# A four-layer model and a second block on one core: first loads in another order, eight norm weights turned apart, the other parameters turned in mid round

## The chip, the cores and the metric

The kernel runs on one NeuronCore of a Trainium2 chip. The metric is the device time of one execution in microseconds (us); lower is better. Engines are named PE (TensorE, matrix products), PEld (its weight loads), ACT (ScalarE), DVE (VectorE), POOL (GpSimd) and SP (SyncE, which here only issues transfers).

## What is computed

Two blocks, all in float32, with 256 tokens of 1024 features. The first block has four layers. Each is: norm, a mixer, norm and add, norm, a gated feed-forward with a short convolution, norm and add. The mixers are dilated attention (layers 0 and 3), a short convolution (1) and a conformer convolution (2).

```python
def rms_norm(x, g):
    xf = x.astype(jnp.float32)
    y = xf * lax.rsqrt(jnp.mean(xf * xf, axis=-1, keepdims=True) + EPS_RMS)
    return (y * g.astype(jnp.float32)).astype(x.dtype)

h = x
for i in range(DEPTH):
    a = rms_norm(h, mix_norm_pre[i])
    if kind == 0:
        m = dilated_attention_mixer(a, positions, attn_w_qkv[j], attn_w_o[j])
...
    h = h + rms_norm(m, mix_norm_post[i])
    f = conv_ffn(rms_norm(h, ffn_norm_pre[i]), ffn_w_in[i], ffn_w_conv[i], ffn_w_out[i])
    h = h + rms_norm(f, ffn_norm_post[i])
```

The attention mixer starts with `qkv = a @ w_qkv` and turns the first 16 of each head's 64 query and key features by angles: positions times eight frequencies, then cosine and sine. The second block adds 16 meta tokens and has a feed-forward, a mixer of two attentions (one uses a scalar `lam` from four short vectors) and another feed-forward. Only the head of the program, the first norm and the first rounds of `qkv`, is changed.

## The kernel before, in words

**Split products.** Each weight matrix streams from DRAM in slabs of 1 MB: 128 partitions x 8 chunks of the contraction (k) x 256 columns. A slab lands in `raw`, one of two slots. ACT copies it in a rounded format to `w_hi` (`split_hi`, L1123), DVE subtracts to get the rest `w_lo` (`split_lo`, L1508), and that releases the slot for SP's next load (semaphore `lo_ready`, `load`, L1054). The activations are split alike, into `a_hi` (ACT, L1163) and `a_lo` (DVE, L1546). A product is three matmuls: hi x hi, lo x hi, hi x lo (`mm3`, L2065 to L2067).

**Rounds.** A phase of kind "qk" has 12 rounds. A round is two slabs, and four output tiles of 128 columns by 256 tokens, in PSUM banks 0 to 3; each tile is 24 matmuls. Tiles 0 and 1 use the first slab, 2 and 3 the second. DVE takes each tile out of PSUM and rotates it (`rope`, L1560 to L1565), which needs the tables `rope_tab` (L1704, L1705), and these need the row of 1/rms of all tokens (`rpre`).

**The first round** differs, since the norm is folded into it. PE turns the tokens chunk by chunk into features by tokens (transposes with `ident`, L2095), ACT multiplies by the norm's weight for that chunk and rounds (`a_hi`), DVE makes `a_lo`. PE does for each k four matmuls as soon as `a_hi` is there (L2149, L2150) and two more when `a_lo` is (L2154), so tiles 0 and 1 grow side by side. The four groups k = 1 to 4 are each followed by the two transposes of chunk k + 3. The 1/rms is found beside this: DVE takes moments of the tokens (L1593, four times), combines them (L1598, L1603), ACT takes the root (L1169), DVE inverts it and spreads it on a diagonal (L1614, L1617), and PE makes a row of it (L2183, between tiles 2 and 3), which ACT copies (L1182).

**The head of the program.** Every engine runs its own instructions in their written order and waits on semaphores. All the small parameters, the norms' weights among them, come as 25 small transfers into `p_stage`, issued one third each by SP, ACT and POOL (`load_params`, L1008). PE turns them (eight transposes, L2056), ACT copies them out as `par` (L1108). DVE makes the arguments of sine and cosine (L1471 to L1483), ACT the sines (L1111, L1112), DVE the tables (L1487 to L1490). A product with `ones` (L2062) and an exponential (L1114) give `lam`. Only behind all this do ACT and DVE split the first two slabs, and PE turn the tokens. SP issues `ident`, the tokens `x` (into `res`), the constants, the positions, the parameters, and then the first two slabs.

The engines' streams are written out by hand, so nothing but that order and the semaphores sets when a thing runs.

## Time and profile before

| | us |
|---|---|
| median of 3 runs | 2232.04 |
| lowest, highest | 2229.54, 2234.45 |
| the profiled execution | 2237.26 |
| its span, first to last instruction | 2235.4 |
| PE busy in it | 2173.1 (97%) |
| DVE busy | 1507.9 (67%) |
| ACT busy | 1013.0 (45%) |
| POOL busy | 472.7 (21%) |
| moved from and to DRAM | 350.27 MB, 157 GB/s |

The span leaves out about 1.9 us around it (2237.26 - 2235.4). The shares are means over the whole program. The stretch that the change touches is the first 45 us or so, and has to be read from the trace of that stretch.

### The profile page before, as it was taken

The page shows a single profiled execution, that of the slowest core. Times are in us where ns is not written, and L with a number is a line of the kernel's source. Part 1 is how long each engine was busy: PE and PEld are TensorE (multiplying, and loading weights), DVE is VectorE, ACT ScalarE, POOL GpSimd, SP SyncE. Part 2 cuts the span into 40 slices and gives each one's busy share as a digit, 9 for nine tenths or more (in the row PEclk, how much of TensorE's full clock was granted, in tenths as well). Part 3 has the DMA queues.
Part 4 walks back from the last instruction along what each step waited for, and adds up shares of the span by engine and source line. Part 5 has one row for each costly group of instructions (what it writes and reads, how often), then busy time and mean ns, then how long its engine had stood idle before and what let it go on. Part 6 is the DMA issues. An engine that isn't in the chain of part 4 may idle for free.

```text
span 2235.4 us, 43447 instructions
## 1 busy us (share of the span) xinstructions
PE 2173.1 (97%) x16284; PEld 2000.7 (89%) x16307; DVE 1507.9 (67%) x2452; ACT 1013.0 (45%) x1363; POOL 472.7 (21%) x510
## 2 busy tenths in 40 slices
PE   6999999999999999999999999999999999989999
PEld 5998779989999888799899977899799999769999
DVE  6884768857688667588588748788465555645553
ACT  4334555544455442555443345555443343444442
POOL 2220004510135233044122200155023100100330
PEclk9999999999999999999999999999999999889999
DMA  5555225555645644155555551355645545104554
GB/s 167 181 183 188 75 82 188 187 194 180 206 151 187 203 148 141 48 188 188 193 174 184 180 182 38 123 188 187 200 149 171 176 162 179 38 1 150 181 184 143
DMA packets 299894, 350.27 MB, mean 157 GB/s; under 512 B 7494, under 2 KB 254940, under 8 KB 299804
## 3 DMA queue, kind: packets, MB, share of 16 engines
q1 hardware_dynamic: 298082, 347.07, 46.8%
q10 hardware_dynamic: 1466, 1.80, 0.2%
q8 instruction: 59, 0.97, 0.2%
q14 instruction: 31, 0.25, 0.0%
q0 software_dynamic: 256, 0.17, 0.0%
HBM read 346.34 MB, written 2.68 MB: 156 GB/s over the span
## 4 chain that ended last, share of the span: by engine, by line
PE 90%; DVE 3%; ACT 3%; DMA 1%; issue 1%; SPq 0%; ACTq 0%; DVEq 0%
PE ps L2065 25%; PE ps L2067 25%; PE ps L2066 25%; PE ps L2417 2%; PE ps L2388 1%; PE ps L2364 1%; PE ps L2375 1%; ACT w_hi L1123 1%; DVE w_lo L1508 1%; PE ps L2154 1%; PE ps L2149 1%; PE ps L2150 1%; PE ps L950 1%; DMA raw<-in_ffn_w_in_dram 1%; DMA raw<-in_cc_w_pw_dram 1%
## 5 line engine op out<-in xcount | busy, mean ns | idle before, releaser
L1508 DVE TENSOR_TENSOR w_lo<-raw,w_hi 128x2048 fp32r<-128x2048 f32 (+3 forms) x312 | 700.8, 2247 | 464.3 <-ACT w_hi L1123 464.2
L2065 PE MATMUL ps<-a_hi,w_hi 128*128 128x256 f32 (+1 forms) x3176 | 897.3, 283 | 4.1 <-DVE w_lo L1508 2.1
L2067 PE MATMUL ps<-a_hi,w_lo 128*128 128x256 f32 (+1 forms) x3176 | 896.6, 282 | 0.0
L2066 PE MATMUL ps<-a_lo,w_hi 128*128 128x256 f32 (+1 forms) x3176 | 896.6, 282 | 0.0
L1123 ACT CAST w_hi<-raw 128x2048 fp32r<-128x2048 f32 (+2 forms) x320 | 591.8, 1850 | 564.1 <-PE ps L2067 539.8
L2065 PEld LDWEIGHTS ps<-a_hi,w_hi 128*128 128x128 f32 x3176 | 599.7, 189 | 6.7 <-issue 3.2
L2067 PEld LDWEIGHTS ps<-a_hi,w_lo 128*128 128x128 f32 x3176 | 600.5, 189 | 0.0
L2066 PEld LDWEIGHTS ps<-a_lo,w_hi 128*128 128x128 f32 x3176 | 597.0, 188 | 0.1
L1988 POOL TENSOR_TENSOR hs<-sg,cv 128x256 f32<-128x256 f32 x88 | 65.4, 744 | 680.4 <-DVE cv L1824 680.4
L1995 POOL CAST hid_hi<-hs 128x256 f32 (+3 forms) x132 | 135.9, 1030 | 323.8 <-DVE hs L1870 309.6
L2067 PE MATMUL ps<-w_hi,hid_lo 128*128 128x512 f32 x480 | 189.7, 395 | 0.0
L2065 PE MATMUL ps<-w_hi,hid_hi 128*128 128x512 f32 x480 | 189.0, 394 | 0.3 <-issue 0.3
L2066 PE MATMUL ps<-w_lo,hid_hi 128*128 128x512 f32 x480 | 188.8, 393 | 0.0
L1305 ACT ACTIVATE cv<-ps,par 128x256 f32<-128x256 f32 x176 | 82.2, 475 | 209.0 <-DVE ps L1553 204.9
L1824 DVE SCALAR_TENSOR_TENSOR cv<-ps,par,cv 128x255 f32<-128x255 f32 (+1 forms) x352 | 152.2, 478 | 25.9 <-ACT cv L1305 22.4
L1997 POOL TENSOR_TENSOR hid_lo<-hs,hid_hi 128x256 f32 (+3 forms) x132 | 139.2, 1054 | 22.0 <-POOL hid_hi L1995 21.0
L2027 POOL TENSOR_TENSOR qk<-rope_cos,rope_sin 128x256 f32 x96 | 79.1, 824 | 282.6 <-DVE rope_sin L1565 282.6
L1553 DVE TENSOR_TENSOR ps<-ps,rpre 128x256 f32<-128x256 f32 (+1 forms) x244 | 103.3, 430 | 36.0 <-PE ps L2067 29.5
L2065 PE MATMUL ps<-hid_hi,w_hi 128*128 128x256 f32 (+1 forms) x416 | 119.1, 286 | 1.1 <-DVE hid_lo L821 1.1
L2067 PE MATMUL ps<-hid_hi,w_lo 128*128 128x256 f32 (+1 forms) x416 | 118.9, 286 | 0.0
L2066 PE MATMUL ps<-hid_lo,w_hi 128*128 128x256 f32 (+1 forms) x416 | 118.6, 285 | 0.0
L2065 PEld LDWEIGHTS ps<-w_hi,hid_hi 128*128 128x128 f32 x480 | 90.7, 189 | 20.9 <-issue 0.8
(326 smaller groups left out, 2748.8 us busy)
## 6 DMA issues: line engine op xcount, KB each, us to landing
raw<-in_ffn_w_in_dram SPq DMA_DIRECT2D x88, 1024.0 KB, 5.0
raw<-in_attn_w_qkv_dram SPq DMA_DIRECT2D x72, 1024.0 KB, 4.9
raw<-in_ffn_w_out_dram SPq DMA_DIRECT2D x32, 1024.0 KB, 5.0
raw<-in_ffn_w_gate_dram SPq DMA_DIRECT2D x22, 1024.0 KB, 5.1
raw<-in_ffn_w_up_dram SPq DMA_DIRECT2D x22, 1024.0 KB, 5.1
raw<-in_ffn_w_down_dram SPq DMA_DIRECT2D x16, 896.0 KB, 4.6
raw<-in_sc_w_in_dram SPq DMA_DIRECT2D x12, 1024.0 KB, 5.1
raw<-in_ffn_w_out_dram SPq DMA_DIRECT2D x16, 768.0 KB, 4.3
```

Source lines behind the costliest of these rows:

```text
L1123: act.copy(o, src).then_inc(hi_ready, 1)
L1305: act.activation(cv[:, j, :], ps[:, j, 0:SEQ], ACT.Copy, scale=g).then_inc(tap_ready, 1)
L1508: dve.tensor_tensor(o, src, hi.bitcast(F32), ALU.subtract).then_inc(lo_ready, 1)
L1553: dve.tensor_tensor(tile, tile, rpre[:, 0:w], ALU.mult).then_inc(scaled, 1)
L1824: return dve.scalar_tensor_tensor(out=cv[:, j, back:SEQ], in0=ps[:, j, 0:SEQ - back], scalar=g, in1=cv[:, j, back:SEQ], op0=ALU.mult, op1= ...
L1988: pool.tensor_tensor(hs[:, j, 0:w], sg[:, j, 0:w], cv[:, 2 + j, :], ALU.mult).then_inc(hid_mul, 1)
L1995: pool.tensor_copy(hi, hs[:, j, 0:w]).then_inc(hid_hi_ready, 1)
L1997: pool.tensor_tensor(lo, hs[:, j, 0:w], hi.bitcast(F32), ALU.subtract).then_inc(hid_ready, 1)
L2027: pool.tensor_tensor(o, rope_cos[:, j, :], rope_sin[:, j, :], ALU.add).then_inc(rope_ready, 1)
L2065: pe.matmul(o, wh, xh, start=start, stop=False)
L2066: pe.matmul(o, wh, xl, start=False, stop=False)
L2067: return pe.matmul(o, wl, xh, start=False, stop=stop)
```

## The change

- SP's order of loads: `ident`, the first half of the first slab (k = 0 to 3, own semaphore `raw_first`), the two halves of `x`, the second half of the slab, the second slab; then the four vectors of `lam`, the parameters, the mask, the block constant.
- The eight weights of the first norm come by a transfer of their own (ACT's queue) into `gain0_stage`, are turned apart by one small transpose, and are copied to `gain0`. ACT issues only this, the positions and the frequencies; the parameters are now shared between SP and POOL.
- PE runs 6 matmuls of 512 columns on constants ahead of that transpose and 10 behind it; nothing reads their results, and the bank is written anew later.
- The first slab is split in two halves: ACT and DVE split half 0 early, half 1 behind the second chunk of activations. PE waits for the second half ahead of k = 4 only.
- The second slab is split behind the eight chunks, on ACT and on DVE.
- DVE does the arguments of sine and cosine around the first half's split; sines and tables come behind the second slab.
- The eight transposes of the parameters and the product for `lam` move on PE between tile 2 and tile 3 of the first round (`turn_params`); ACT copies them behind the third slab's rounding (`first_params`), and makes `identb` and `maskb` behind the row (`first_casts`).
- `fold`, `gq8`, `sub08` and `lam` move on DVE to the start of the phase "v".

The diff, cut:

```diff
@@ sync
-            for t in range(2):
-                sp.dma_start(h_tok[:, t, :], xv[:, t, :]).then_inc(x_landed, 16)
-            cst = A["const"]
-            sp.dma_start(blk64[:], cst[:, C_BLK:C_BLK + P]).then_inc(const_landed, 16)
-            sp.dma_start(freq, cst[:, C_FREQ:C_FREQ + 2]).then_inc(const_landed, 16)
-            sp.dma_start(mask_f[:], cst[:, C_MASK:C_MASK + 1024]).then_inc(const_landed, 16)
-            sp.dma_start(pos_i[:], A["positions"].to_broadcast([P, SEQ])).then_inc(pos_landed, 16)
+            first, w0 = slab_view(raw, streams[0], 0, 0), streams[0].src(0, 0)
+            sp.dma_start(first[:, 0:4, :], w0[:, 0:4, :]).then_inc(raw_first, 16)
+            for t in range(2):
+                sp.dma_start(h_tok[:, t, :], xv[:, t, :]).then_inc(x_landed, 16)
+            sp.dma_start(first[:, 4:, :], w0[:, 4:, :]).then_inc(raw_landed[0], 16)
+            sp.dma_start(slab_view(raw, streams[0], 1, 1), streams[0].src(0, 1)).then_inc(raw_landed[1], 16)
...
@@ scalar
-            load_params(act, 1, par_landed)
...
+            act.dma_start(gain0_stage[:], g0[0:KD, :]).then_inc(ident_landed, 16)
+            act.dma_start(pos_i[:], A["positions"].to_broadcast([P, SEQ])).then_inc(pos_landed, 16)
+            act.dma_start(freq, A["const"][:, C_FREQ:C_FREQ + 2]).then_inc(pos_landed, 16)
+            act.wait_ge(par_turned, 1)
+            act.copy(gain0[:], ps[:, 0, 0:KD]).then_inc(par_ready, 1)
...
-            split_hi(streams[0], 0, 0)
-            split_hi(streams[0], 0, 1)
-            act.wait_ge(par_ready, 2)
+            act.wait_ge(raw_first, 16)
+            act.copy(first[0][:, 0:4, :], first[1][:, 0:4, :]).then_inc(hi_half, 1)
+            act.wait_ge(par_ready, 1)
...
+                        if not n and k == 1:
+                            act.wait_ge(raw_landed[0], 16)
+                            act.copy(first[0][:, 4:, :], first[1][:, 4:, :]).then_inc(hi_ready, 1)
+                    if not n:
+                        split_hi(ph.dense, 0, 1)
+                        first_tables()
...
@@ tensor
+            warm_up(6)
+            pe.wait_ge(ident_landed, 32)
+            pe.transpose(ps[:, 0, 0:KD], gain0_stage[:], ident[0:KD, 0:KD]).then_inc(par_turned, 1)
+            warm_up(10)
...
                     tile(None, 2)
+                    if not n:
+                        turn_params()
                     if tok:
                         spread_row()
                     tile(None, 3)
```

On PE the head of the program stood like this (a `ps` is PSUM, `res` holds the tokens):

```order
L2056 MATMUL ps<-ident,p_stage 128x128 [waits par_landed_pool,par_landed,ident_landed]
L2056 MATMUL ps<-ident,p_stage 128x128 x6
L2056 MATMUL ps<-ident,p_stage 128x39
L2062 MATMUL ps<-small,ones 128x2 [waits lprod_ready,start_set,par_ready]
L2095 MATMUL ps<-ident,res 128x128 [waits x_landed,lam_exp]
L2095 MATMUL ps<-ident,res 128x128 x7
L2149 MATMUL ps<-a_hi,w_hi 128x256 [waits drained_a,ahi_ready,lo_ready]
```

Now the parameters are gone from it, and the products that nobody reads (L2114) stand in their place:

```order
L2114 MATMUL ps<-maskb,identb 128x512 [waits start_set]
L2114 MATMUL ps<-maskb,identb 128x512 x5
L2118 MATMUL ps<-ident,gain_stage 128x8 [waits ident_landed]
L2114 MATMUL ps<-maskb,identb 128x512 x10
L2165 MATMUL ps<-ident,res 128x128 [waits x_landed]
L2165 MATMUL ps<-ident,res 128x128 x7
L2225 MATMUL ps<-a_hi,w_hi 128x256 [waits drained_a,ahi_ready,par_ready,lo_half]
```

The tokens' transposes wait for `x` alone, and the first product for a half slab.

On DVE, from the sine arguments' end to the first round's moments, before:

```order
L1492 TENSOR_SCALAR small<-par 128x1 [waits par_ready]
L1493 TENSOR_SCALAR small<-par 128x1
L1495 SCALAR_TENSOR_TENSOR small<-small 128x1 [waits lam_exp]
L1508 TENSOR_TENSOR w_lo<-raw,w_hi 128x2048 [waits hi_ready,lam_ready]
L1508 TENSOR_TENSOR w_lo<-raw,w_hi 128x2048 [waits hi_ready]
L1546 SCALAR_TENSOR_TENSOR a_lo<-ps,par,a_hi 128x256 [waits ahi_ready,x_landed]
L1593 BN_STATS hstat<-res 128x6
```

and now (L1500 is the last of the first four steps on the angles, L1505 to L1512 the rest of them):

```order
L1500 TENSOR_SCALAR trig_93<-trig_93 128x256 [waits chain]
L1542 TENSOR_TENSOR w_lo<-raw,w_hi 128x1024 [waits hi_half,chain]
...
L1512 TENSOR_SCALAR trig_96<-trig_96 128x256
L1596 SCALAR_TENSOR_TENSOR a_lo<-ps,gain,a_hi 128x256 [waits ahi_ready,x_landed]
L1596 SCALAR_TENSOR_TENSOR a_lo<-ps,gain,a_hi 128x256 [waits ahi_ready]
L1542 TENSOR_TENSOR w_lo<-raw,w_hi 128x1024 [waits hi_ready]
L1596 SCALAR_TENSOR_TENSOR a_lo<-ps,gain,a_hi 128x256 [waits ahi_ready] x4
L1641 BN_STATS hstat<-res 128x6
...
L1557 TENSOR_TENSOR w_lo<-raw,w_hi 128x2048 [waits hi_ready]
L1682 TENSOR_TENSOR small<-small 64x2 [waits lam_landed]
L1641 BN_STATS hstat<-res 128x6
```

The slab's halves stand among the angles and the chunks, the second slab behind the chunks, and one of the four moments behind that.

## Rows read from the trace of the kernel before

**Rows 1.** The page: PE's busy time, share of the span and instructions.
```profile
PE 2173.1 (97%) x16284; PEld 2000.7 (89%) x16307; DVE 1507.9 (67%) x2452; ACT 1013.0 (45%) x1363; POOL 472.7 (21%) x510
```

**Rows 2.** Busy time by stretch: us, each engine's busy time (count), clock, DMA share, GB/s.
```profile
13.00:23.60 10.60, 4.54 (x18) 3.61 (x18) 6.10 (x18) 9.29 (x13) 0.00 (x0) 1.00 0.55 182
55.00:100.00 45.00, 45.00 (x383) 45.00 (x382) 36.34 (x86) 14.86 (x9) 11.86 (x16) 1.00 0.55 182
```

**Rows 3.** Who waited for whom, 0 to 60 us: us in total, times, longest.
```profile
PE ps L2056 <- DMA p_stage<-in_a_k_norm_dram: 13.3, 1, 13.3
...
PE ps L2149 <- DVE w_lo L1508: 2.2, 1, 2.2
...
PE ps L2065 <- DVE rope_cos L1561: 1.9, 1, 1.9
...
PE ps L2154 <- DVE a_lo L1546: 1.4, 1, 1.4
```

**Rows 4.** Timeline: end of the moments to round two (start, duration, engine, line, operation).
```profile
33.57 0.35 DVE L1603 SCALAR_TENSOR_TENSOR hstat<-hstat 128x1 f32<-128x1 f32 x2
...
35.86 1.89 ACT L1123 CAST w_hi<-raw 128x2048 fp32r<-128x2048 f32 x1
...
37.77 2.29 DVE L1508 TENSOR_TENSOR w_lo<-raw,w_hi 128x2048 fp32r<-128x2048 f32 x1 [2.62 <-ACT w_hi L1123]
...
42.34 0.35 PE L2065 MATMUL ps<-a_hi,w_hi 128*128 128x256 f32 x1 [1.86 <-DVE rope_cos L1561]
```

**Rows 5.** Transfers issued in 0 to 60 us: count, KB each, median us to landing.
```profile
res<-in_x_dram SPq DMA_DIRECT2D x2, 512.0 KB, 5.6
...
p_stage<-in_ffn_w_conv_dram POOLq DMA_DIRECT2D x1, 64.0 KB, 5.6
```

**Rows 6.** The tile `res`: issues of its loads, and how long they took to land.
```profile
L1019 SPq DMA_DIRECT2D res<-in_x_dram x2: 421/422/424, 1.2 to 1.7; - x2
...
DMA to landing us min/median/max: 5.0/5.6/6.2
```

**Rows 7.** Busy time of one stretch of 1 us; the last column is GB/s.
```profile
8.00:9.00 1.00, 0.00 (x0) 0.00 (x0) 0.00 (x0) 0.00 (x0) 0.00 (x0) 1.00 1.03 340
```

**Rows 8.** Timeline of DVE: the angles and the first two slabs' rests.
```profile
11.21 0.29 DVE L1471 CAST trig<-pos_i 128x256 f32<-128x256 int32 x1 [7.85 <-DMA pos_i<-in_positions_dram]
...
12.58 1.35 DVE L1476 SCALAR_TENSOR_TENSOR trig<-trig,trig 128x256 f32<-128x256 f32 x3
...
15.29 0.29 DVE L1483 TENSOR_SCALAR trig<-trig 128x256 f32<-128x256 f32 x1
...
21.26 4.49 DVE L1508 TENSOR_TENSOR w_lo<-raw,w_hi 128x2048 fp32r<-128x2048 f32 x2 [1.70 <-ACT w_hi L1123]
```

**Rows 9.** Groups by line and shape, 0 to 43 us: count, busy us, mean ns.
```profile
L1546 DVE SCALAR_TENSOR_TENSOR a_lo<-ps,par,a_hi 128x256 fp32r<-128x256 f32 x8 | 3.8, 475 | 1.8 <-ACT a_hi L1163 1.8
L1593 DVE BATCH_NORM_STATS2 hstat<-res 128x6 f32<-128x512 f32 x4 | 2.7, 682 | 0.0
...
L1163 ACT ACTIVATE a_hi<-ps,par 128x256 fp32r<-128x256 f32 x8 | 3.5, 478 | 6.5 <-PE ps L2095 6.5
```

**Rows 10.** Timeline of PE in the first round: products of 256 columns, early and late.
```profile
27.23 0.41 PE L2149 MATMUL ps<-a_hi,w_hi 128*128 128x256 f32 x1
27.44 0.41 PE L2150 MATMUL ps<-a_hi,w_lo 128*128 128x256 f32 x1
...
30.52 0.28 PE L2149 MATMUL ps<-a_hi,w_hi 128*128 128x256 f32 x1
30.64 0.28 PE L2150 MATMUL ps<-a_hi,w_lo 128*128 128x256 f32 x1
```

**Rows 11.** Busy time by stretch; the granted clock is third from the end.
```profile
2000.00:2010.00 10.00, 7.52 (x26) 5.69 (x26) 0.58 (x2) 1.46 (x5) 0.00 (x0) 0.50 0.01 2
2010.00:2020.00 10.00, 8.94 (x52) 8.65 (x53) 3.01 (x3) 3.54 (x4) 0.00 (x0) 0.65 0.15 48
```

**Rows 12.** Timeline of DVE at the start of the phase "v".
```profile
170.22 2.29 DVE L1508 TENSOR_TENSOR w_lo<-raw,w_hi 128x2048 fp32r<-128x2048 f32 x1 [1.41 <-ACT w_hi L1123]
```

More of the change, by code:

```diff
@@ L1048, in _, with load @@
                                  ).then_inc(hot_landed, 16)
-                def load(i, j, first=False):
+                def load(i, j):
                     src = ph.src(i, j)
-                    if not first:
-                        sp.wait_ge(lo_ready, i * ph.spb + (ph.slab(j) - 1))
+                    sp.wait_ge(lo_ready, i * ph.spb + (ph.slab(j) - 1))
                     sp.dma_start(slab_view(raw, ph, j, ph.slot(j)), src).then_inc(raw_landed[ph.slot(j)], 16)
@@ L1082, in _ @@
                 if ph.s0 == 0:
-                    for j in range(2):
-                        load(0, j, first=True)
                     lo = 1
@@ L1180, in _ @@
                         split_hi(ph.dense, 1, 0)
+                        first_params()
                     act.wait_ge(row_done, B["tok"] + 1)
                     act.copy(rpre[:, 0:w], ps[:, 7, 0:w]).then_inc(row_ready, 1)
+                    if not ph.dense.off:
+                        first_casts()
                 elif ph.kind == "prenorm":
@@ L1499, in split_lo, with first_low @@
+            first = [slab_view(t, streams[0], 0, 0) for t in (w_lo, raw, w_hi)]
+            def first_low(ready, count, half):
+                o, src, hi = (t[:, 4 * half:4 * half + 4, :] for t in first)
+                dve.wait_ge(ready, count)
+                dve.tensor_tensor(o, src, hi.bitcast(F32), ALU.subtract).then_inc((lo_half, lo_ready)[half], 1)
+            first_angles()
+            first_low(hi_half, 1, 0)
+            first_rests()
             def split_lo(ph, i, j):
@@ L1675, in _ @@
                 elif ph.kind == "v":
+                    if not ph.no:
+                        first_small()
                     def body(i, is_last):
@@ L2145, in _ @@
                     for k in range(KD):
+                        if not n and k == 4:
+                            slab_split(ph, 0, 0)
                         pe.wait_ge(ahi_ready, KD * n + k + 1)
@@ L2219, in _ @@
                 elif ph.kind == "v":
+                    if not ph.no:
+                        pe.wait_ge(par_ready, 3)
+                        pe.wait_ge(lam_exp, 1)
                     with pe.Fori(0, ph.n) as i:
```

175 lines of the change are left out of this document (101 added, 74 removed).

## The prediction

> **What bounds the kernel now.** The page comes first: PE is busy 97% of the span [rows 1], so time can come only from the places where PE stands still or runs slowly. The table of stretches shows where one is: from 13 to 23.6 us PE is busy 4.54 of 10.6 us, and by 55 us it is busy without a break [rows 2]. The list of waits names what lies ahead of that: 13.3 us on the last parameter's landing [rows 3]. Behind it the timeline has the angles on DVE from 11.21 us and the two slabs' rests at 21.26 us, 4.49 us for both [rows 8]; DVE cannot begin them earlier because the angles, the tables and lam stand ahead. The end of the head is the start of round two, 42.34 us, where PE had waited 1.86 us for DVE's rotation [rows 3, 4]. From there PE runs full and every load is two slots ahead, so I count what the change moves at 42.34 us as moved for the whole program, one to one.
>
> The chain into 42.34 starts at the end of the moments: the last combination ends at 33.57 + 0.35 = 33.92; then come ACT's root and a table load, the third slab's rounding (35.86), its rest (37.77), the tables and the first rotation, and PE at 42.34 [rows 4]. That is **8.42 us from the moments' end to round two**. Durations below without a group are single operations of this same timeline. Nothing in this chain is taken away by the change, so the question becomes when the moments end.
>
> **Step 1, the loads.** The first 512 KB piece of x stood second in SP's queue, issued at 1.2 us; the two pieces took 5.0 and 6.2 us [rows 6]. I take 5.0 for the first, landing at 6.2, and 6.2 for the second, issued at 1.7, landing at 7.9. The half slab now has the first one's place and size: it lands at **6.2** (if it has less company from the other queues, 5.0). x has 524 KB more ahead of it: at 340 GB/s [rows 7] that is 1.5 us, so x lands at **9.4**. The slab's second half follows at 10.9, the second slab at about 14.0.
>
> **Step 2, DVE's first part.** The positions and frequencies are issued on ACT's queue by about 2.4 us. No row shows that queue's landings. Small transfers on POOL's queue took 5.6 us [rows 5], which gives 8.0 at the late end; ident took 2.1 by the wait that it ended, which gives 4.5 at the early end. I take 6.0, in the middle, since x's company is as in the POOL row but POOL prepares its transfers itself. The first four steps on the angles took 12.58 - 11.21 = 1.37 us [rows 8]: done at 7.4. ACT rounds the half slab in half of 1.89 us [rows 4], 6.2 to 7.2. DVE's rest of it is a quarter of 4.49, 1.1 us: to 8.5. The remaining angles took from 12.58 to 15.29 + 0.29 = 15.58, 3.0 us [rows 8]: to **11.5**. Meanwhile PE turns the tokens from 9.4, and ACT has the first chunk at 9.4 + 0.5 + 0.48 [rows 9] = 10.4. So DVE, not the tokens, sets the first a_lo.
>
> **Step 3, the eight chunks.** Between 11.5 and the second slab's rest DVE has eight a_lo at 0.475 (3.8 us), three moments at 0.68 (2.0) [rows 9] and the second half's rest, 1.1: 6.9, with starts in between 7.1 us, so **18.6**. PE's own need for a chunk is six products at 0.12 us [rows 10] and two transposes, 0.95 us, for k = 1 to 4, less than DVE's stretch around the second half's rest; ACT is through with the second slab at about 18.1 (last chunk 16.2, and 1.89). Both are hidden by little, under 1 us.
>
> **Step 4, the second slab and the moments' end.** The rest of the second slab is half of 4.49, 2.2 us: 20.8. Here PE stands still for some 2 us, a wait that the change adds: tile 2 begins at 20.8. Then the lam product (0.15), the fourth moment (0.68) and the combinations: in the trace before they ran from 33.26 to 33.92, 0.7. The moments end at **22.3**.
>
> **Step 5, behind it.** The 8.42 us stay if nothing new enters. Three things are new. DVE's tables (1.1 us) come behind the moments, in a stretch where DVE would wait for the third slab's rounding (2.62 us idle [rows 4]): nothing. On ACT the parameters' copies and the exponential, some 1.6 us in all, stand ahead of the row, while DVE does the third slab's 2.2 us: hidden by about 0.2 us, the tightest cover here; if it is gone, each tenth costs a tenth. On PE eight transposes and the lam product, about 1.3 us at full pace, lie between tiles 2 and 3: tile 2 ends at 20.8 + 24 x 0.118 = 23.6, tile 3 at 28.0, against 22.3 + 8.4 = 30.7 for round two. Hidden by 2.7 us. Later edits: the mask's casts on ACT (1.35 us) fall where ACT waits on PE; five small DVE operations at the start of "v" (about 0.9 us) have 1.41 us of idle time to fall in [rows 12]. The halving of the slab adds one instruction each on ACT and DVE, below 0.1 us. The 16 unread products run before x lands, six from about 1.4 us at 0.43 us each, ten behind the small transpose; at half rate throughout they end at 8.3 if ident and the weights are there at 4, at 10.6 if the weights land as late as 6.2. The late end costs 1.2 us of the tokens' start, of which 1.1 are covered by DVE's angles.
>
> **The sum.** 33.92 - 22.3 = **11.6 us less**. Against the profiled execution that is 2237.26 - 11.6 = 2225.7; that execution stands 5.2 us above the median of the three runs, so for the median 2232.04 - 11.6 = 2220.4, and I say **2220.5 us**. Least and most by unknown terms: positions early, 1.0 more (then the tokens bind); positions at 8.0, 2.0 less; x 1 us later than DVE's 11.5 would need, 1 less; row's cover gone, 0.5 less.
>
> **The clock.** PE's products of 256 columns started 0.21 us apart at 27.23 and 0.12 apart at 30.52 [rows 10]: 256 columns at 1.2 GHz and, nearly, at 2.4 GHz. It had done two bursts with holes of 2.2 and 1.4 us [rows 3], and rose after working from 26.2 us on without a break. So the first chunks ran at half rate, and the unread products are to have the clock up beforehand. Even at half rate PE was not the last link before 26 us. So in my sum the higher clock buys nothing by itself; it keeps PE hidden behind DVE in step 3.
>
> The Trainium skill (TensorE: Matmul & The Clock Gate, "HAM oscillation — how this bites in real kernels") says that waits between bursts can send the array back to half rate each time. This speaks against the gain, since the change has such waits. The trace has the fall too, as the next part says.
>
> **Rivals.**
>
> A. **The clock falls again in the holes.** The unread products end at 7 to 8.3 us, x lands at 9.4, PE works about half of the time until 11.5, and stands 2 us ahead of tile 2. For it: late in the program PE lost the clock between 2000 and 2010 us, 0.50 granted, and had 0.65 of it in the next ten, after holes of 1 to 1.6 us among short work [rows 11]. Against it: behind the hole of 1.9 us that ends at 42.34 [rows 3] the next products are 0.11 to 0.12 us apart in the timeline. Price: at half rate throughout, the chunks cost PE 4 x 1.77 + 4 x 1.28 = 12.2 us in place of DVE's 7.1, so 5.1; tile 2 and the parameters' transposes cost 2.3 + 1.0, of which about 1.7 is covered: 6.7 at most. If only part of it is slow, 2 to 3. Time 2223.3 likely, 2227.1 at worst.
>
> B. **Loads later than reckoned.** ACT's queue shares the 16 engines with 3 MB of SP's. Positions at 8 us and x at 11: a_lo starts near 13.5. Time 2222.5 to 2224. For it: the 5.6 us of POOL's small transfers and 7.3 us for the positions before; against it: those stood behind x, and these don't.
>
> C. **Slower, by a wait in mid round.** PE now stands between tiles 2 and 3 until all 25 parameters and the four lam vectors are there, and tile 3, the row and round two are queued behind. SP issues its 13 parameters behind 3.1 MB of slabs and tokens. Needed at 23.6 us; covered until about 26. Slower only from a landing at 26 + 11.6 = 38 us. Before, the last parameter landed at 13.3; two slabs more at 340 GB/s are 6.2 us, some 17 at most. Each us past 26 costs one; at 45 us the time would be 2239. Little speaks for it.
>
> D. **The change moves the head only**, and round two still starts near 42: if DVE's chain had some other last link, such as the sines' table loads on ACT ahead of the root. They are 1.28 us each; the sines end about 20, the root's table 21.3, needed at 22.3. Covered by 1 us; with it gone 1 us less gain, not all.
>
> **How the numbers follow.** Forecast as summed 0.60, A 0.25, B 0.11, C 0.02, D or a smaller miss of that kind 0.02. The forecast's own range is 2217 to 2222.5: the terms give 10 to 12.6 us, and the median of a few runs moves by up to 2.5 us, as the three shown do. Widened to take in A's likely part and B, the range is 2216.5 to 2225.5. A measurement of this kernel can tell about 0.2%, 4.5 us, from no change. The forecast's 11.5 us is 0.52%; A at its worst leaves 4.9 us, still just over; half of that worst corner, D and unforeseen covers give 0.06 for the same; C and its like 0.02 for slower. Faster: 0.92.
>
> **What the next profile would show.** Right: the first product that is read near 10 to 11 us, tile 2 near 21, round two's first product near 30.7 with PE waiting for the rotation, and the rest shifted by the same amount. Step 2 is wrong if DVE's angles start much off 6.0; step 3 if DVE waits for a_hi between chunks, or products of 256 columns are 0.21 us apart behind 11 us (rival A); step 5 if the tables wait for the row, or PE waits for a parameter between tiles 2 and 3 (rival C). The prediction as a whole is wrong if round two starts later than 35 us, or if the shift at 42 us is not the shift at the end.

## The result, and the profile after

| | before | after |
|---|---|---|
| median | 2234.45 (11 runs, 2229.54 to 2240.09) | 2228.16 (11 runs, 2225.38 to 2233.23) |
| the profiled execution, its span | 2237.26, 2235.4 | 2230.04, 2228.2 |
| moments' end | 33.92 | 27.98 |
| round two's first product | 42.34 | 36.21 |

The ratio is 0.997, 95% interval 0.9961 to 0.9979: 6.3 us faster. The forecast was 11.5 us less and 2220.5 us, in a range up to 2225.5. The direction was right, the size about half, and the time is outside the range. 2.4 us of the 7.7 that it is too low are the baseline: the kernel before has 2234.45 as the median of 11 runs, where the three shown first gave 2232.04. The other 5.2 us are the prediction's own: with the right baseline its range would have reached to 2227.9, and the time is outside that too. Of the kernels further down, e2 had one of its seven executions at 7419.3 us, which is left out of its median.

The span is 7.2 us shorter and round two starts 6.13 us earlier (42.34 - 36.21). So the head carries most of it. The rest, 1.1 us, lies behind round two. That long part took between 2187.3 and 2195.6 us in the thirteen profiled executions of this document, so 1.1 us there says nothing. So the question is why round two starts at 36.2 and not at 30.7.

The timeline of the changed kernel answers to [rows 4, 8, 9]. Its columns are start and duration in us, the engine, line and operation, and in brackets how long the engine stood and what released it.

```profile
7.97 1.04 ACT L1162 CAST w_hi<-raw 128x1024 fp32r<-128x1024 f32 x1 [3.23 <-DMA raw<-in_attn_w_qkv_dram]
...
10.43 0.29 DVE L1497 CAST trig<-pos_i 128x256 f32<-128x256 int32 x1 [8.54 <-DMA small<-in_const_dram]
...
11.77 1.17 PE L2165 MATMUL ps<-ident,res 128*128 128x128 f32 x8 [4.31 <-DMA res<-in_x_dram]
...
13.47 0.41 PE L2226 MATMUL ps<-a_hi,w_lo 128*128 128x256 f32 x1
...
13.68 0.41 PE L2225 MATMUL ps<-a_hi,w_hi 128*128 128x256 f32 x1
...
15.84 0.87 DVE L1596 SCALAR_TENSOR_TENSOR a_lo<-ps,gain,a_hi 128x256 fp32r<-128x256 f32 x2
...
19.42 0.48 DVE L1596 SCALAR_TENSOR_TENSOR a_lo<-ps,gain,a_hi 128x256 fp32r<-128x256 f32 x1 [0.79 <-ACT a_hi L1179]
...
24.32 2.29 DVE L1557 TENSOR_TENSOR w_lo<-raw,w_hi 128x2048 fp32r<-128x2048 f32 x1 [0.59 <-ACT w_hi L1138]
...
26.67 0.58 PE L2136 MATMUL ps<-a_hi,w_hi 128*128 128x256 f32 x1 [2.58 <-DVE w_lo L1557]
...
27.63 0.35 DVE L1651 SCALAR_TENSOR_TENSOR hstat<-hstat 128x1 f32<-128x1 f32 x2
```

Three things are late at once. The half slab is rounded from 7.97 us (forecast 6.2), the positions and frequencies let DVE start at 10.43 (forecast 6.0), and x is turned from 11.77 (forecast 9.4). DVE's stretch from there to the first a_lo is 5.41 us (15.84 - 10.43), where the forecast had 5.5. So the first a_lo is 4.3 us late because DVE's start is. Then come 8.48 us to the second slab's rest (24.32 - 15.84), where the forecast had 7.1; DVE waits for a_hi in it, and PE's products are 0.21 us apart at 13.47 and 13.68.

The end of the head shows that the length of step 5 held.

```profile
31.64 2.29 DVE L1557 TENSOR_TENSOR w_lo<-raw,w_hi 128x2048 fp32r<-128x2048 f32 x1 [2.08 <-ACT w_hi L1138]
...
32.96 0.37 ACT L1205 COPY rpre<-ps 128x256 f32<-128x256 f32 x1 [0.26 <-PE ps L2259]
...
36.21 0.35 PE L2136 MATMUL ps<-a_hi,w_hi 128*128 128x256 f32 x1 [0.45 <-DVE rope_cos L1611]
```

From the moments' end to round two are 8.23 us (36.21 - 27.98), before 8.42. The row is done at 33.33 (32.96 + 0.37), 0.6 us before the third slab's rest at 33.93. PE waits there for the rotation, and for no parameter, but only 0.45 us; the prediction had it ready 2.7 us ahead. Tile 2, from 26.67 us on, ran at half rate:

```profile
27.00:30.00 3.00, 3.00 (x16) 3.00 (x16) 2.43 (x12) 2.58 (x5) 0.00 (x0) 0.55 0.64 207
```

The granted clock, third number from the end, is 0.55 there.

The list of DMA issues of the changed kernel, first 35 us (size each, median us from issue to landing), stands against [rows 5, 6]:

```profile
raw<-in_attn_w_qkv_dram SPq DMA_DIRECT2D x2, 512.0 KB, 8.6
res<-in_x_dram SPq DMA_DIRECT2D x2, 512.0 KB, 8.5
...
pos_i<-in_positions_dram ACTq DMA_DIRECT2D x1, 128.0 KB, 5.7
...
small<-in_const_dram ACTq DMA_DIRECT2D x1, 1.0 KB, 8.6
```

The positions took 5.7 us from 1.38. The later of the two to land was the transfer of the frequencies, 1 KB in all, issued at 1.79 behind them on the same queue: it took 8.6 us. The table of stretches shows what the big transfers met meanwhile (the last number of a row is GB/s, the one before it the DMA engines' busy share, before that the granted clock). First the changed kernel, then the kernel before.

```profile
3.00:4.00 1.00, 1.00 (x4) 0.15 (x2) 0.00 (x0) 0.55 (x1) 1.00 (x3) 1.00 0.62 165
4.00:5.00 1.00, 1.00 (x4) 0.43 (x4) 0.00 (x0) 0.17 (x1) 1.00 (x3) 1.00 0.66 160
5.00:6.00 1.00, 1.00 (x5) 0.33 (x4) 0.00 (x0) 0.00 (x0) 1.00 (x3) 1.00 0.71 208
6.00:7.00 1.00, 1.00 (x6) 0.49 (x5) 0.00 (x0) 0.00 (x0) 1.00 (x3) 1.00 1.03 380
```

```profile
4.00:5.00 1.00, 0.00 (x0) 0.00 (x0) 0.00 (x0) 0.00 (x0) 1.00 (x3) 1.00 1.00 388
...
9.00:10.00 1.00, 0.00 (x0) 0.00 (x0) 0.00 (x0) 0.00 (x0) 0.00 (x0) 1.00 0.82 166
```

From 3 to 6 us all transfers together move 0.53 MB. At some 387 GB/s, as before from 4 to 6 us, it would be 1.16 MB. Not all of the 0.63 MB missing is owed to the positions, as the rate was low from 3 to 4 us in the kernel before too (162 GB/s). The kernel e9 below, which has no such load, moved 0.99 MB in these 3 us. Against it 0.46 MB are missing, or 1.2 us at that rate, of the 1.8 us that the half slab and 2.4 that x came late. The kernel before has a low second as well, 166 GB/s from 9 to 10 us, near the landing of its positions at 11.1 us (3.8 + 7.3). Small parameter loads ran there too, so that row alone proves nothing, but the prediction did not ask about it.

The clock, in the same view of the changed kernel:

```profile
12.00:14.00 2.00, 1.85 (x12) 1.54 (x10) 1.93 (x4) 1.58 (x3) 0.00 (x0) 0.66 1.11 337
14.00:18.00 4.00, 1.93 (x9) 1.64 (x9) 3.86 (x10) 0.94 (x3) 0.00 (x0) 0.50 0.52 110
18.00:20.00 2.00, 2.00 (x14) 2.00 (x13) 1.12 (x3) 0.47 (x1) 0.00 (x0) 0.63 0.90 279
20.00:24.00 4.00, 4.00 (x36) 3.88 (x34) 3.05 (x6) 2.93 (x4) 0.00 (x0) 1.00 0.74 250
```

PE had stood for 4.31 us before x. The eight transposes behind that are still quick, 1.17 us; the products from 13.3 us on are not, and PE stands again for 2.1 us from 14.3 on. Between 14 and 18 us it is granted 0.50, the 1.2 GHz level, and it is back at 1.00 only from 20 us. The Trainium skill (TensorE: Matmul & The Clock Gate, "HAM oscillation — how this bites in real kernels") has it that waits for transfers between bursts put the array back to the slow rate; here the trace agrees, with these 0.50.

### The profile page after: what moved, and what is told of

It is laid out like the page before. It is cut to its first block, busy times and chain, and to the rows that moved or that the text cites. A ratio compares the mean times of both kernels' runs of the same rounds, so it can differ in the third digit from the quotient of the medians.

```text
span 2228.2 us, 43510 instructions
## 1 busy us (share of the span) xinstructions
PE 2176.5 (98%) x16324; PEld 1999.6 (90%) x16324; DVE 1507.0 (68%) x2455; ACT 1011.1 (45%) x1364; POOL 475.0 (21%) x514
## 4 chain that ended last, share of the span: by engine, by line
PE 90%; DVE 4%; ACT 3%; DMA 2%; issue 1%; ACTq 0%; SPq 0%; DVEq 0%
PE ps L2136 25%; PE ps L2138 25%; PE ps L2137 25%; PE ps L2498 2%; PE ps L2469 1%; PE ps L2445 1%; PE ps L2456 1%; ACT w_hi L1138 1%; DVE w_lo L1557 1%; PE ps L2230 1%; PE ps L2225 1%; PE ps L2226 1%; PE ps L953 1%; DMA raw<-in_ffn_w_in_dram 1%; DMA raw<-in_sc_w_in_dram 1%
## 5 line engine op out<-in xcount | busy, mean ns | idle before, releaser
L1557 DVE TENSOR_TENSOR w_lo<-raw,w_hi 128x2048 fp32r<-128x2048 f32 (+4 forms) x311 | 697.6, 2243 | 463.2 <-ACT w_hi L1138 463.1
L1138 ACT CAST w_hi<-raw 128x2048 fp32r<-128x2048 f32 (+3 forms) x319 | 589.9, 1849 | 562.6 <-PE ps L2138 528.2
L2137 PEld LDWEIGHTS ps<-w_lo,hid_hi 128*128 128x128 f32 x480 | 90.4, 188 | 21.1
```

Source lines behind the costliest of these rows:

```text
L1138: act.copy(o, src).then_inc(hi_ready, 1)
L1557: dve.tensor_tensor(o, src, hi.bitcast(F32), ALU.subtract).then_inc(lo_ready, 1)
L2137: pe.matmul(o, wh, xl, start=False, stop=False)
```

## The experiments

The theory was: the head is one chain, the landing of what DVE's angles need, DVE's 5.4 us, the eight chunks, the rest; the loads are late because the positions, one row of 1 KB read into all 128 partitions, slow all transfers while they run, and the frequencies are queued behind them. The rivals were: the clock (PE at half rate in the chunks) is what costs; x or the half slab is the bound; DVE has too much work, whatever lands; the gain comes from another part of the change than the parameters' move.

Each row of the table is one kernel: where DVE takes the positions, where ACT starts on the half slab, where PE turns x, the first a_lo, the second slab's rest, the moments' end and round two, in us of its own profiled execution; then the median, and its ratio to the kernel before on the same chip with the 95% interval. The column x is when PE turns the tokens, which can be later than their landing.

| kernel | positions | half slab | x | a_lo | rest | moments | round two | median | ratio |
|---|---|---|---|---|---|---|---|---|---|
| before | 11.21 | - | 19.43 | 25.67 | 21.26 (both) | 33.92 | 42.34 | 2234.45 | 1 |
| after | 10.43 | 7.97 | 11.77 | 15.84 | 24.32 | 27.98 | 36.21 | 2228.16 | 0.9970 [0.9961, 0.9979] |
| e1 | 8.75 | 5.54 | 10.92 | 14.17 | 22.95 | 26.61 | 34.85 | 2225.32 | 0.9964 [0.9950, 0.9978] |
| e2 | 10.42 | 8.10 | 11.87 | 15.83 | 24.50 | 28.16 | 36.40 | 2227.65 | 0.9967 [0.9955, 0.9979] |
| e3 | 9.47 | 7.81 | 11.43 | 14.88 | 22.27 | 25.93 | 34.17 | 2225.61 | 0.9964 [0.9952, 0.9976] |
| e4 | 9.05 | 11.31 | 8.86 | 16.50 | 25.83 | 29.49 | 37.73 | 2229.12 | 0.9981 [0.9970, 0.9992] |
| e5 | 10.07 | 5.47 | 8.62 | 15.49 | 24.84 | 28.50 | 36.73 | 2230.77 | 0.9979 [0.9966, 0.9992] |
| e6 | 10.43 (POOL) | 8.29 | 11.92 | 13.23 | 21.53 | 25.73 | 35.54 | 2227.30 | 0.9966 [0.9951, 0.9982] |
| e7 | 10.14 | 7.88 | 21.13 | 22.72 | 30.55 | 34.21 | 42.44 | 2236.45 | 1.0002 [0.9986, 1.0019] |
| e8 | 8.62 (POOL) | 5.20 | 10.66 | 11.91 | 20.59 | 24.45 | 33.77 | 2223.28 | 0.9951 [0.9934, 0.9967] |
| e9 | 5.24 | 5.48 | 11.11 | 12.44 | 20.12 | 23.78 | 32.03 | 2222.96 | 0.9943 [0.9929, 0.9958] |
| e11, after again | 10.04 | 7.52 | 11.32 | 15.46 | 24.15 | 27.81 | 36.05 | 2228.94 | 0.9974 [0.9964, 0.9984] |
| e12 | 4.98 | 5.88 | 11.22 | 12.40 | 20.22 | 23.88 | 33.70 | 2223.19 | 0.9942 [0.9927, 0.9956] |

Medians move by a few us between kernels whose heads differ by less; the column for round two is the sharper reading.

### e1: the frequencies ahead of the positions

```diff
-            act.dma_start(pos_i[:], A["positions"].to_broadcast([P, SEQ])).then_inc(pos_landed, 16)
             act.dma_start(freq, A["const"][:, C_FREQ:C_FREQ + 2]).then_inc(pos_landed, 16)
+            act.dma_start(pos_i[:], A["positions"].to_broadcast([P, SEQ])).then_inc(pos_landed, 16)
```

> The changed kernel with one edit: ACT issues the frequencies ahead of the positions. In the changed kernel the frequencies were issued last on ACT's queue and landed at 10.4 us, the positions at 7.1; DVE's angles waited for them, and with them the first half slab's rest and the first a_lo (15.84 us). Theory 1 (the frequencies' landing is the last link): they land below 8.5 us, the angles start at 7 to 8.5, the first a_lo at about 13 to 13.5 (the tokens, turned by 12.4, then bind), the moments end at 25 to 25.7 instead of 27.98, and the time falls by 2 to 3 us against the changed kernel, to about 9 us under the one before. Theory 2 (x's landing at 11.8 us is the last link): the first a_lo stays within 0.3 us. Theory 3 (the clock is what counts): moments' end stays within 0.5 us since the chunks still run at half rate.

The timeline of e1, and a row of its table of stretches:

```profile
5.54 1.05 ACT L1162 CAST w_hi<-raw 128x1024 fp32r<-128x1024 f32 x1 [0.80 <-DMA raw<-in_attn_w_qkv_dram]
...
8.75 0.29 DVE L1497 CAST trig<-pos_i 128x256 f32<-128x256 int32 x1 [6.86 <-DMA pos_i<-in_positions_dram]
```

```profile
6.00:7.00 1.00, 0.95 (x5) 0.22 (x3) 0.00 (x0) 0.59 (x1) 1.00 (x3) 1.00 0.57 158
```

In front, the frequencies take 3.7 us, and the positions are now the last, 6.9 us from their issue. The low rate has moved with them, from 3 to 6 us to 6 to 7 us (158 GB/s; 350 from 4 to 5), and the half slab, no longer caught in it, is there 2.4 us earlier. DVE starts 1.7 us earlier, and so does the first a_lo, at 14.17 where the expectation had 13 to 13.5; round two is 1.4 us earlier.

### e2 and e3: none of the unread products, and 26 in place of the 10

```diff
-            warm_up(6)
+            warm_up(0)
...
-            warm_up(10)
+            warm_up(0)
```

> The changed kernel without its 16 unread products. They end at 7.45 us, PE then stands 4.3 us for x, and the granted clock is 0.50 from 13 to 19 us all the same. Theory 1: nothing is lost, moments' end within 0.3 us of 27.98, time within 1.5 us of the changed kernel. Rival (they do hold the clock up or bring the rise forward): the products of 256 columns go to 0.12 us apart later than 20 us and the moments end 1 us or more later.

```diff
-            warm_up(10)
+            warm_up(26)
```

> The changed kernel with 26 unread products behind the small transpose in place of 10, so that they end near 11 us and the hole ahead of x falls from 4.3 to under 1 us. If the half rate between 13 and 20 us costs what I read from the trace (three waits of DVE for a_hi, 0.8 us each), the products are 0.12 us apart from the first, the stretch from the first a_lo to the second slab's rest shrinks from 8.5 to 7.1 us, and moments' end comes 1 to 1.5 us earlier, near 26.6. If the holes of 2 us behind it bring the clock down anyway, the stretch stays at 8.5. If the unread products run past x's landing, the tokens' transposes start later than 11.8 us by what they overrun.

Without them round two does not move beyond the scatter: 36.40 against 36.21, and 36.05 in a second profile of the changed kernel (e11). The timeline of e2 shows what the 16 products did buy:

```profile
11.87 1.97 PE L2165 MATMUL ps<-ident,res 128*128 128x128 f32 x8 [8.77 <-DMA res<-in_x_dram]
...
14.06 0.41 PE L2225 MATMUL ps<-a_hi,w_hi 128*128 128x256 f32 x1
14.28 0.41 PE L2226 MATMUL ps<-a_hi,w_lo 128*128 128x256 f32 x1
```

x is turned in 1.97 us without them and in 1.17 with them, but the first a_lo stands behind DVE's angles in both, at 15.83 and 15.84. The first chunk's products are 0.21 us apart in both. With 26 in the second place there is no hole ahead of x. The timeline of e3, and its table of stretches:

```profile
12.90 0.28 PE L2226 MATMUL ps<-a_hi,w_lo 128*128 128x256 f32 x1
13.02 0.28 PE L2225 MATMUL ps<-a_hi,w_hi 128*128 128x256 f32 x1
...
14.88 0.87 DVE L1596 SCALAR_TENSOR_TENSOR a_lo<-ps,gain,a_hi 128x256 fp32r<-128x256 f32 x2
...
22.27 2.29 DVE L1557 TENSOR_TENSOR w_lo<-raw,w_hi 128x2048 fp32r<-128x2048 f32 x1 [0.61 <-ACT w_hi L1138]
```

```profile
12.00:14.00 2.00, 1.24 (x9) 0.82 (x7) 1.83 (x6) 1.83 (x4) 0.00 (x0) 1.00 1.11 344
...
24.00:27.00 3.00, 2.39 (x11) 2.39 (x12) 2.90 (x12) 2.57 (x4) 0.00 (x0) 0.54 0.33 97
```

The products are 0.12 us apart and the clock is 1.00, and from the first a_lo to the second slab's rest are 7.39 us, where the changed kernel has 8.48 (8.69 in e11) and the forecast 7.1. So the clock costs **1.1 us** in the chunks, or 1.3 by e11. (PE's wait of 2.0 us for the first a_lo did not bring it down here.) The rest of the 2.0 us by which round two is earlier is DVE's start, 0.96 us earlier in this execution, which the edit doesn't explain (e11, with no edit at all, has it 0.39 earlier). Tile 2 still runs at half rate behind its wait of 2.6 us (0.54 granted from 24 to 27 us), and that costs nothing: DVE's chain covers it.

### e4 and e5: x first, and the positions behind x

```diff
-            sp.dma_start(first[:, 0:4, :], w0[:, 0:4, :]).then_inc(raw_first, 16)
             for t in range(2):
                 sp.dma_start(h_tok[:, t, :], xv[:, t, :]).then_inc(x_landed, 16)
+            sp.dma_start(first[:, 0:4, :], w0[:, 0:4, :]).then_inc(raw_first, 16)
```

> The changed kernel with x issued ahead of the first half slab. x should land near 9.5 us instead of 11.8, the half slab near 10 to 11 instead of 8.0. Theory 1 (the frequencies' landing binds): DVE's angles still start at 10.4, so the first a_lo stays at 15.8 within 0.5, or comes later by up to 1 if the half slab's rounding ends behind 12 us; moments' end within 1 us of 27.98. Theory 2 (x's landing binds): first a_lo and moments' end come 2 us earlier.

```diff
                 sp.dma_start(h_tok[:, t, :], xv[:, t, :]).then_inc(x_landed, 16)
+            sp.dma_start(pos_i[:], A["positions"].to_broadcast([P, SEQ])).then_inc(pos_landed, 16)
...
-            act.dma_start(pos_i[:], A["positions"].to_broadcast([P, SEQ])).then_inc(pos_landed, 16)
```

> The changed kernel with the positions' load (128 partitions that all read the same 1 KB row) issued by SP behind x instead of by ACT at 1.4 us. In the changed kernel all transfers together moved 165, 160 and 208 GB/s from 3 to 6 us; with the frequencies first the dip stood at 6 to 7 us (158), with the positions later. If this one load causes the dip: 300 GB/s or more from 3 to 6 us, the half slab lands near 6 instead of 8.0, x near 9.5 to 10 instead of 11.8, and a dip appears behind x. If the dip comes from something else (the start of the transfers, 1 KB pieces of the slab): no change before 6 us, x lands at 11.5 or later. In either case DVE's angles start late, behind the positions, at 11 us or more, so the first a_lo is not earlier than 15.8 and the total is the same or up to 2 us longer.

With x ahead, PE turns it at 8.86 us, but the half slab is there only at 11.3, PE waits 3.8 us for its rest, the first a_lo is 0.7 us later and round two 1.5 us. x was not the bound. In e5 both big loads are early, 5.47 and 8.62, and the first a_lo is only 0.35 us earlier, since DVE takes the positions at 10.07. So neither big load bounds it alone; what DVE's angles wait for does.

Round two is 0.5 us later in e5 all the same, and the chunks are why: they take 9.35 us (9.33 in e4) in place of 8.48. PE had stood for 3.0 us ahead of its first product and for 2.6 us ahead of the first one that reads a_lo, and is then at half rate for longer: the granted clock is 0.50 from 16 to 20 us and 0.75 from 20 to 22, where the changed kernel is back at 1.00 from 20. So a rise that comes later cost up to 0.9 us more than in the changed kernel. Products of e5, still 0.22 us apart, and its table of stretches:

```profile
18.53 0.41 PE L2226 MATMUL ps<-a_hi,w_lo 128*128 128x256 f32 x1
...
18.75 0.41 PE L2225 MATMUL ps<-a_hi,w_hi 128*128 128x256 f32 x1
```

```profile
4.00:5.00 1.00, 1.00 (x4) 0.43 (x4) 0.00 (x0) 0.17 (x1) 1.00 (x3) 1.00 1.12 390
...
8.00:9.00 1.00, 0.59 (x4) 0.38 (x4) 0.00 (x0) 0.00 (x0) 0.00 (x0) 1.00 0.87 84
```

The rate is full where the changed kernel had 160, and it falls to 84 GB/s from 8 to 9 us, where the positions now run.

### e6 and e8: the angles on POOL

```diff
-            first_angles()
             first_low(hi_half, 1, 0)
-            first_rests()
...
+            pool.wait_ge(pos_landed, 32)
+            plink(pool.tensor_copy(trig[0][:], pos_i[:]))
+            plink(pool.tensor_scalar(trig[1][:], trig[0][:], freq[:, 0:1], None, ALU.mult))
```

POOL does the same steps, the three fused ones as two each; `plink` makes each wait for the one before.

> The changed kernel with the arguments of sine and cosine made on POOL (three fused steps become six) instead of on DVE, so that the half slab's rest and a_lo no longer stand behind them. Theory (the frequencies' landing and 4.4 us of angles on DVE are the last link before the first a_lo): DVE makes the half slab's rest at 9.1, the first a_lo comes at about 12.9 instead of 15.84, set by x at 11.8; the moments end 2 to 3 us earlier, at 25 to 26 (with the clock at half rate PE then becomes the next link). POOL needs some 8 to 12 us from 10.4 us on, until 19 to 23, just in time for the sines at 22 to 24; if POOL is slower than that, the sines and with them ACT's root come late and part is given back. Rival (x or the clock binds): first a_lo earlier but the second slab's rest still near 24.3.

e8 is e6 with the two lines swapped as in e1, and 24 unread products in the second place.

> Three edits together: frequencies ahead of the positions, angles on POOL, 24 unread products behind the small transpose so that the clock is held until x. First a_lo at 12 to 12.5 us, set by x near 11 to 11.5; chunks at full rate, second slab's rest at about 19 to 19.5 (second slab landed by 16), moments' end near 23 to 23.5 instead of 27.98, round two near 31.5. Time 4 to 4.5 us below the changed kernel, about 10 us below the one before. If tile 2 runs at half rate behind the hole of 2 to 2.5 us, 0 to 1 us less.

In e6 DVE's chain is relieved: the first a_lo comes at 13.23, right behind a_hi. The gain is lost at the other end. POOL needs from 10.43 to 25.26 us, and ACT's sines wait for it:

```profile
21.65 2.76 POOL L2053 TENSOR_TENSOR trig<-trig,trig 128x256 f32<-128x256 f32 x1
...
25.29 0.42 ACT L1113 ACTIVATE trig<-trig 128x256 f32<-128x256 f32 x1 [2.49 <-POOL trig L2055]
```

The root and the third slab's rounding stand behind the sines on ACT, so the stretch from the moments' end to round two grew from 8.23 to 9.81 us.

e8 reaches round two at 33.77, not at the 31.5 that it was made for. Part of the miss is the same: that stretch took 9.32 us. The other part lies in the chunks, 8.68 us from the first a_lo to the second slab's rest, though PE is at its full rate. With the first a_lo at 11.91 us another load is the last link, the second half of the first slab, which ACT and then DVE wait for:

```profile
12.90 1.05 ACT L1185 CAST w_hi<-raw 128x1024 fp32r<-128x1024 f32 x1 [0.76 <-DMA raw<-in_attn_w_qkv_dram]
...
13.98 1.23 DVE L1543 TENSOR_TENSOR w_lo<-raw,w_hi 128x1024 fp32r<-128x1024 f32 x1 [1.20 <-ACT w_hi L1185]
```

### e7: the parameters turned at the head again

```diff
             warm_up(10)
+            pe.wait_ge(par_landed, 16 * (n_par_loads - n_par_loads // 2))
+            pe.wait_ge(par_landed_pool, 16 * (n_par_loads // 2))
+            for t in range(n_par_tiles):
```

The eight transposes and ACT's copies go ahead of the tokens; the first norm's weights still come apart, and the lam product stays in mid round.

> The changed kernel with one part undone: the eight transposes of the parameters stand on PE ahead of the tokens again, and ACT copies them there; the lam product stays in mid round. SP issues its parameters from 11 to 16.4 us, behind the slabs, and they land about 2.5 to 3 us later. So PE can turn the tokens only at 19.5 to 21 us instead of 11.8, the moments end near 34 to 36, round two starts 6 to 8 us later than in the changed kernel, and the time is that of the kernel before or up to 3 us above. This is the part that the gain rests on. If the load order alone made the gain, round two would stay near 36.

```profile
18.52 2.01 PE L2124 MATMUL ps<-ident,p_stage 128*128 128x128 f32 x8 [10.31 <-DMA p_stage<-in_a_k_norm_dram]
```

PE waits 10.3 us for the last parameter, and round two starts at 42.44: the kernel before (ratio 1.0002). The other parts of the change together buy nothing without this one. But with the new order of loads the parameters come behind the slabs, and PE turns them at 18.52 us where the kernel before did at 13.32. So the other parts win back some 5 us that this delay costs. How much the move of the parameters would bring with the old order of loads was not run, so the gain is not divided between the two.

### e9: the positions as one row, spread by PE

```diff
-            act.dma_start(pos_i[:], A["positions"].to_broadcast([P, SEQ])).then_inc(pos_landed, 16)
             act.dma_start(freq, A["const"][:, C_FREQ:C_FREQ + 2]).then_inc(pos_landed, 16)
+            act.dma_start(pos_i[0:1, :], A["positions"]).then_inc(pos_landed, 16)
...
+                dve.tensor_copy(trig[5][0:1, :], pos_i[0:1, :]).then_inc(pos_cast, 1)
+                dve.wait_ge(pos_spread, 1)
+                link(dve.tensor_copy(trig[0][:], ps[:, 1, 0:SEQ]))
...
+            pe.matmul(ps[:, 1, 0:SEQ], ones[0:1, :], trig[5][0:1, :], start=True, stop=True).then_inc(pos_spread, 1)
-            warm_up(10)
+            warm_up(14)
```

> The positions are loaded once, 1 KB to one partition, and PE spreads them to 128 partitions by a product with ones (bank 1, read before the first product needs it); frequencies ahead of them on ACT's queue; 14 unread products behind. The run with the positions behind x showed the half slab at 5.4 and x at 8.6 us once the load of 128 partitions from one row was out of the way. Theory (that load delays everything behind it, and DVE's angles are the next link): no stretch under 240 GB/s between 4 and 9 us, x turned at 8.6 to 9, the angles start at 5.5 to 6.5, first a_lo at 11.5 to 12.3, moments' end at 23 to 24 instead of 27.98, round two at 31 to 32, and the time 4 to 5 us below the changed kernel. Rival (the dip is bound to the start of transfers as such): x stays at 11 or later and the moments end at 25 or later.

The timeline of e9, and two rows of its table of stretches:

```profile
5.24 0.28 DVE L1498 CAST trig<-pos_i 1x256 f32<-1x256 int32 x1 [3.35 <-DMA pos_i<-in_positions_dram]
5.48 1.04 ACT L1163 CAST w_hi<-raw 128x1024 fp32r<-128x1024 f32 x1 [0.73 <-DMA raw<-in_attn_w_qkv_dram]
...
6.79 4.48 PE L2117 MATMUL ps<-maskb,identb 128*128 128x512 bf16 x14
6.90 0.42 DVE L1500 COPY trig<-ps 128x256 f32<-128x256 f32 x1 [1.37 <-PE ps L2124]
...
11.11 1.04 PE L2171 MATMUL ps<-ident,res 128*128 128x128 f32 x8
...
12.44 0.87 DVE L1599 SCALAR_TENSOR_TENSOR a_lo<-ps,gain,a_hi 128x256 fp32r<-128x256 f32 x2
...
32.03 0.35 PE L2142 MATMUL ps<-a_hi,w_hi 128*128 128x256 f32 x1 [0.30 <-DVE rope_cos L1614]
```

```profile
3.00:4.00 1.00, 1.00 (x4) 0.16 (x2) 0.00 (x0) 0.41 (x1) 1.00 (x3) 1.00 0.78 237
4.00:5.00 1.00, 0.55 (x2) 0.18 (x1) 0.00 (x0) 0.17 (x1) 1.00 (x3) 1.00 1.13 375
```

No low rate is left behind the first 4 us: 374 to 397 GB/s in every us from 4 to 8. DVE has the spread positions at 6.90, the first a_lo comes at 12.44, the chunks take 7.68 us, and round two starts at 32.03, 4.2 us before the changed kernel. This is 1.3 us from the forecast's 30.7, from nearly the landings that the forecast had: the half slab is there at 5.48 and x landed at 8.9 us (issued at 2.2, 6.7 to land). PE turned x only at 11.11, where the expectation had 8.6 to 9, because its 14 unread products ran until 11.27; that did not delay the first a_lo, which stands behind DVE's angles.

e9 changes three things at once: the frequencies go first, the row is spread by PE, and the unread products reach up to x. Against e1, which has the first of them, the first a_lo is 1.7 us earlier; that is the row's part. The chunks are 1.1 us shorter than e1's 8.78; the products are 0.12 us apart in e9 and 0.21 in e1, and e3 found 1.1 for that too. The median is 2222.96, 6.0 us below the changed kernel's on the same chip (e11, 2228.94); the two intervals, 0.9929 to 0.9958 and 0.9964 to 0.9984, don't meet. Only 4.0 of the 6.0 us are seen at round two (36.05 in e11); where the other 2.0 arise is not shown, and medians scatter by that much.

### e11 and e12: the changed kernel again, and the third slab earlier

e11 is the changed kernel, unedited, beside e9 and e12.

> The changed kernel itself, unedited, as a second profile on the same chip as the others of this call: how far its head moves from run to run. Frequencies landing between 9.4 and 10.5 us, moments' end 27 to 28.2, round two 35.2 to 36.4 us, time 6 to 8 us under the kernel before.

e12 is e9 with the third slab rounded ahead of the sines:

```diff
                     if not n:
                         split_hi(ph.dense, 0, 1)
+                        split_hi(ph.dense, 1, 0)
                         first_tables()
...
-                        split_hi(ph.dense, 1, 0)
```

> As the one with the positions in one row, and ACT rounds the third slab ahead of the sines and the root instead of behind them (it waits only for its load and for tiles 0 and 1). In all runs so far ACT does root, a table load and only then this 1.9 us, with DVE idle for 2.1 to 2.6 us. If the 8.2 us from the moments' end to round two are set by this order, DVE finds the slab rounded, and round two comes 1 to 2 us earlier than in the run with the positions in one row, near 30; then PE (tile 3's end) and the row bind. If the sines or the slab's load bind instead, it comes 0 to 1 us later.

```profile
22.97 1.90 ACT L1139 CAST w_hi<-raw 128x2048 fp32r<-128x2048 f32 x1 [2.78 <-DMA raw<-in_attn_w_qkv_dram]
```

e11 gives the changed kernel's readings once more. e12 missed: the third slab landed only at 22.97, so ACT stood 2.78 us and the sines and the root came later, and round two at 33.70 instead of 32.03. The load was issued at 15.88, about 1 us after its slot was free, with the mask's 512 KB ahead of it, and took the 7.1 us from there. The expectation had not ruled this out: it gave 0 to 1 us later if the load binds, and it was 1.7.

## Why the prediction was wrong, step by step

- **What bounds the kernel, and the shift.** Held. The gain is seen in the head, and e7 shows that it hangs on the parameters' move. From round two on it is one to one within the scatter: 6.1 us there, 6.3 in the medians. The sign that the prediction had set for being wrong as a whole, round two later than 35 us, came true.
- **Step 1, the loads.** Failed. Half slab 7.97 and x 11.77 instead of 6.2 and 9.4. The estimate took the rate of a stretch in which the positions were not yet moving [rows 7]. With the positions out of the way (e5, e9) the half slab is there by 5.5, and x by 8.6 in e5.
- **Step 2, the start of DVE's angles.** This is the step that cost most: 10.43 instead of 6.0, outside its bounds of 4.5 to 8.0. It took the two transfers on ACT's queue as small ones like POOL's [rows 5]. But one of them fills 128 partitions from one row, and took 5.7 us here and 6.3 to 7.3 in before, e1, e5 and e11; the other stood behind it. Behind it a 1 KB transfer takes 8.6 us, ahead of it 3.7 (e1). The 7.3 us of before stood in the prediction under rival B, put aside as due to x ahead of them. In e1 and e11 they are not queued behind x, and still took 6.9 and 6.3. DVE's own part, 5.5 us, was right (5.41). First a_lo 4.3 us late.
- **Step 3, the eight chunks.** 8.48 us instead of 7.1. Of the 1.4 us, 1.1 are the half rate (e3), which is rival A; the sum had it at nothing. The forecast counted on the unread products holding the clock; they ended 4.3 us before x, and e2 shows that as placed they take nothing off the time.
- **Step 4.** Held: 3.66 us for 3.7 from the rest's start to the moments' end, and PE's new wait is 2.58 us.
- **Step 5.** Held within 0.2 us: 8.23 for 8.42. The row's cover was 0.6 us, not 0.2. PE's cover was 0.45 us, not 2.7, since tile 2 ran at half rate and took 4.3 us (26.67 to 30.97) where the forecast had 2.8. That the length held is in this part luck: a little more, and PE would have been the last link.
- **The sum.** 4.3 + 1.4 - 0.2 = 5.5 us between 30.7 and 36.2. The range was narrow for its own terms: the positions at 8.0 alone give 9.6 us, not 10, and its three unfavourable terms together 8.1.
- **Rivals.** A and B came true together: A in a small form (1.1 us, priced 2 to 3), B larger than priced (a_lo at 15.8, priced from 13.5). They had been given chances as if one excluded the other, and the range held either, not both. Both have one cause, a late x and late angles. C did not happen: the last parameter had landed by 18.5 where PE waited for it (e7), against the 38 us from which it would have cost. (The prediction's 13.3 + 6.2 is 19.5 us, not its "some 17"; nothing hung on it.) D did not happen either.

Three readings are argued, not shown. How the gain divides between the parameters' move and the new order of loads is one, as said at e7. That the spread row costs by its 128 reads of the same place in DRAM, rather than by the number of its pieces, was not tried apart. And why the frequencies land 3 us after the positions when queued behind them stays open. The Trainium skill (DMA: Bandwidth & Descriptors, "Queues, rings and completion order") says that each DMA engine takes turns between the queues it has work for; that would let a transfer on ACT's queue hold up SP's half slab, and the traces agree in that ACT can start on the half slab at 7.97 with the positions beside it and at 5.48 without (e9).

## What to carry to other kernels

Taking the last parameter out of the way helps only down to what waits next, so list what each engine's first instruction waits for and bound every landing by the shape of its transfer, not its size: 128 KB spread from one 1 KB row took 6.9 us to land, and 512 KB of weights beside them 4.3 (e1). Here it paid to load the row into one partition and spread it by a product with ones. Unread products bought time where they reached up to the first read one (e3), and none where they ended 4.3 us before it. When two rivals share a cause, the range has to hold both at once.

## What the runs showed of the hardware

- While a transfer fills 128 partitions from one row of 1 KB, all transfers together moved 83 to 208 GB/s in the lowest seconds (83 in e4, 84 in e5, 158 in e1, 160 to 208 in the changed kernel), and 321 to 412 in the six us behind that in the changed kernel. The DMA engines' busy share in these seconds lay between 0.44 (e3, 99 GB/s) and 0.87 (e5), so what holds the transfers up is not settled by it.
- SP's issue of one short lam vector, behind some 3 MB of its own transfers, took 4.38 us, and the others took 0.6 each. It did not bind here. The row is that of the tile `small` in the changed kernel (least, median and most in ns):

```profile
L1029 SPq DMA_DIRECT2D small<-in_a_lambda_q_dram x2: 592/2486/4380, 4.6 to 9.0; - x2
```

- PE kept its rate behind a wait of 1.9 us before [rows 3], and behind 2.0 us in e3, and was at half rate behind 2.58 us ahead of tile 2, and from some 1.5 us after the 4.31 us ahead of x. In e5 the products just behind a wait of 3.01 us were still 0.12 us apart, and those behind the next, 2.56 us, were at half rate. So these waits don't sort by length alone.
- In the head the granted clock reads 1.00 in stretches where the products of 256 columns are 0.21 us apart (e2, from 12 to 16 us); there the spacing is the safer reading.
- POOL took 0.4 to 1.1 us for a step of 128x256 for which DVE takes 0.3 to 0.45. Four steps took longer, 1.70 and 2.76 us in e6, 1.53 and 2.55 in e8, and each of them ran beside DVE's rest of a slab or half slab. One of these DVE steps was longer too, 1.72 us in e6 in place of 1.22.
